# Shorter VectorE pieces in the page loop, the samples' mixing behind the fourth output product, and the first eight experts from the grid's corner

## The chip, the cores and the metric

The kernel runs on one core of a Trainium2 chip. The metric is the device time of one execution in microseconds (us). The engines are TensorE (PE, with its weight loads PEld), VectorE (DVE), ScalarE (ACT), GpSimd (POOL) and SyncE (SP); each runs its own program, and they meet at semaphores. Data comes from HBM through 16 DMA engines that all queues share.

## The reference, cut to what matters

One inference step of a two-layer decoder: a prompt of 256 tokens and 8 samples with one new token each, all in fp32.

```python
def trunk_layer(x, ...):
    h = rmsnorm(x, norm_mix)
    proj = h @ w_in
    ya = ssd_branch(...)                  # Mamba-2 scan, gated, normed, projected
    yb = mla_branch(...)                  # latent attention; samples read 2048 past tokens from pages
    x = x + (ga * ya + gb * yb) @ w_out
    x = x + peer(rmsnorm(x, norm_ffn), peer_wq, peer_keys, peer_u, peer_v)

def peer(h, ...):                         # per token and each of 8 heads
    q = (tb @ wq).reshape(blk, PEER_HEADS, PEER_D_KEY)
    sc1, i1 = top_k(q[..., :128] . keys[:, 0], 16);  sc2, i2 = top_k(q[..., 128:] . keys[:, 1], 16)
    cand = sc1[..., :, None] + sc2[..., None, :]      # a 16 x 16 grid of sums
    sc, sel = top_k(cand, 16);  idx = cidx[sel]       # 16 experts of 16384
    return sum of softmax(sc) * gelu(u[idx] . tb) * v[idx]
```

## The kernel before

A loop in registers runs the two layers. In each, PE, ACT and DVE follow an order written out by hand; PE passes results to ACT through a ring of four PSUM banks (`wide`) and to DVE through another (`aux`). A full ring holds PE back.

A layer has four stages. *Projections and scan* (to 217 us in the first layer). *Page loop*, 217 to 336: 16 halves (`HALVES`), a sample's 2048 tokens in two halves each. In every half PE multiplies scores (`half_scores`), transposes and weighs the pages (`half_turns`, `half_values`), and ACT takes the exponential of the scores whose maximum DVE found. Between these, tables such as `PROMPT_PIECES` put pieces of the prompt's attention and of the scan's projection: the gate's norm `y_sums`, `y_inverse`, `y_normed`; masked scores `prompt_scores`, their maxima and `prompt_probs`.

*Junction*, 336 to 373: PE multiplies the mixed branches with w_out, four blocks of 256 columns for each of the two prompt tiles of 128 tokens (`out(k, t)`), and DVE adds them to x. Among them stand the mixing of the samples' halves, the samples' value heads (`sample_heads`), their latent product (`sample_mla_parts`, `sample_mla`) and output (`out_samples`). Once tile 0 is complete, ACT sums its squares, DVE makes the normed rows `hp[0]`, PE transposes them, and multiplies the queries of heads 0 and 1 (`queries`) and their scores against the keys (`scores`). DVE picks the experts: `best_experts(u)` in 17 pieces for unit u, where a unit is one tile and one head; for unit 0 the numbers of the first eight experts are worked out as soon as they are known (`first_eight`).

*Expert loop*, 373 to 1060: 264 slots (`SLOTS`), 16 per unit. A slot is a gather of 128 rows of 8 KB, 1.05 MB, issued by POOL from the expert numbers `idx` into a ring of 8 places (`RING`). For slot n DVE multiplies the u half with the tokens (`inputs`, L1823), ACT takes the gelu (L2195), DVE builds a diagonal of the weights (`diagonal(n - 1)`, L1832, behind `inputs(n)`), and PE multiplies it with the v half into PSUM (`outputs`, L1218), which frees the place for gather n + 8. The first gathers also wait until their places in SBUF, used by earlier stages, are free: the fifth of them until the samples' output products are done. PE's first outputs wait until DVE has added all of tile 1 and the samples to x, since the outputs' banks are the ones of the ring. Into the slots `STEPS` puts the queries and scores of the next units, and ACT copies these out two slots later (`STEPS.get(n - 2)`), in a fixed place between two gelus. DVE takes up to three pieces of the next unit's `best_experts` a slot.

SP loads the weights. The query weights of four heads (`spare`, a ring block, `early`, another block, 1 MB each) wait for the places that the latent product reads, L2354.

## Time and profile before

| | us |
|---|---|
| median of 3 runs (lowest, highest) | 2122.85 (2122.74, 2126.36) |
| profiled execution, span | 2118.6 |
| what lies around the span (median less span) | 4.25 |
| first layer: first gather issued | 373.20 |
| first layer: PE's first slot outputs | 392.19 |
| second layer: first gather issued | 1421.66 |

The second layer's times are those of the first plus 1048.46 us. Over the span PE is busy 78%, DVE 69%, ACT 23%, POOL 32% (mostly the time in which it writes descriptors of gathers), and the DMA engines moved 749 MB. A timeline row gives the start, the busy time, and in brackets how long the engine had been idle before and what ended that. A share of the DMA engines near 1.00 means that all sixteen were busy.

### The profile page before, as it was taken

The page shows a single profiled execution, that of the slowest core. Times are in us where ns is not written, and L with a number is a line of the kernel's source. Part 1 is how long each engine was busy: PE and PEld are TensorE (multiplying, and loading weights), DVE is VectorE, ACT ScalarE, POOL GpSimd, SP SyncE. Part 2 cuts the span into 40 slices and gives each one's busy share as a digit, 9 for nine tenths or more (in the row PEclk, how much of TensorE's full clock was granted, in tenths as well). Part 3 has the DMA queues.
Part 4 walks back from the last instruction along what each step waited for, and adds up shares of the span by engine and source line. Part 5 has one row for each costly group of instructions (what it writes and reads, how often), then busy time and mean ns, then how long its engine had stood idle before and what let it go on. Part 6 is the DMA issues. An engine that isn't in the chain of part 4 may idle for free. (4 is left out here: it accounts for less than half of the span.)

```text
span 2118.6 us, 30049 instructions
## 1 busy us (share of the span) xinstructions
PE 1662.1 (78%) x10874; PEld 845.5 (40%) x10874; DVE 1452.1 (69%) x3622; ACT 487.8 (23%) x1411; POOL 670.6 (32%) x614
## 2 busy tenths in 40 slices
PE   7999999878787666666789998997777876676665
PEld 6888667523332111111168876773332421111111
DVE  3557543878778878878736565447877878887786
ACT  2246211211111221111222542112121112111112
POOL 0011000444454444444300110004454444444442
PEclk9999999977887676766799999999787876667668
DMA  5458896999999999999844688969999999999997
GB/s 203 149 203 301 288 382 258 365 411 420 419 413 420 403 419 421 420 417 417 361 177 159 215 319 280 387 240 407 404 420 412 421 419 399 421 421 420 412 417 307
DMA packets 135936, 749.04 MB, mean 354 GB/s; under 512 B 16611, under 2 KB 17100, under 8 KB 57298
## 3 DMA queue, kind: packets, MB, share of 16 engines
q0 software_dynamic: 84640, 588.54, 68.0%
q1 hardware_dynamic: 51138, 158.48, 20.7%
q8 instruction: 88, 1.44, 0.3%
q14 instruction: 70, 0.57, 0.1%
HBM read 735.63 MB, written 11.52 MB: 353 GB/s over the span
## 5 line engine op out<-in xcount | busy, mean ns | idle before, releaser
L1218 PE MATMUL ps<-arena 64*64 64x512 f32 x4096 | 743.4, 826 | 388.5 <-DVE arena L1832 386.6
L2454 POOL DMA_INDIRECT arena<-in_peer_uv,arena x528 | 622.9, 1180 | 784.1 <-PE ps L1218 636.6
L1823 DVE CUSTOM_DVE_ANT_0 arena<-arena,h 128x1024 f32<-128x1024 f32 x512 | 627.3, 1225 | 247.8 <-DMA arena<-in_peer_uv,arena 242.0
L1218 PEld LDWEIGHTS ps<-arena 64*64 64x64 f32 x4096 | 139.8, 164 | 938.7 <-DVE arena L1832 891.5
L572 PE MATMUL ps<-ht_tok,wring 128*128 128x264 f32 (+1 forms) x1536 | 363.5, 395 | 2.7 <-DMA wring<-in_w_in 2.7
L2195 ACT ACTIVATE arena<-arena 128x1 f32<-128x1 f32 x528 | 105.8, 203 | 978.6 <-DVE arena L1823 977.4
L572 PEld LDWEIGHTS ps<-ht_tok,wring 128*128 128x128 f32 x1536 | 293.7, 194 | 72.7 <-issue 16.9
L1832 DVE TENSOR_SCALAR arena<-consts,arena 128x64 f32<-128x64 f32 (+1 forms) x528 | 164.7, 312 | 15.0 <-ACT arena L2195 14.8
L572 PE MATMUL ps<-arena,wring 128*128 128x264 f32 x256 | 63.9, 393 | 0.3 <-DVE arena L1533 0.3
L2431 POOL DMA_DIRECT2D nrow<-in_norm_ffn x2 | 1.1, 533 | 184.9 <-PE ps L922 184.9
L572 PE MATMUL ps<-arena,gate 128*128 128x256 f32 x256 | 58.9, 382 | 0.0
L2195 ACT ACT_TABLE_LOAD x40 | 51.3, 1283 | 0.7
L572 PE MATMUL ps<-wring,ht_tok 128*128 128x272 f32 (+2 forms) x192 | 44.8, 391 | 8.2 <-ACTq L1923 8.2
L572 PEld LDWEIGHTS ps<-arena,gate 128*128 128x128 f32 x256 | 47.2, 189 | 9.6 <-issue 3.4
L572 PEld LDWEIGHTS ps<-arena,wring 128*128 128x128 f32 x256 | 46.1, 190 | 8.3 <-DVE arena L1533 0.6
L2417 POOL DMA_DIRECT2D out<-h x16 | 8.6, 535 | 118.6 <-DVE h L1446 118.6
L1750 DVE MAX8 arena<-arena 128x8 f32<-128x128 f32 x136 | 33.0, 284 | 17.0 <-ACT arena L2172 15.8
L2385 POOL DMA_DIRECT2D out<-arena x2 | 1.0, 519 | 135.6 <-DVEq L1369 135.6
L2188 ACT ACT_TABLE_LOAD x34 | 43.6, 1283 | 0.8
L1823 DVE DVE_READ_ACCUMULATOR2_ANT arena<- 128x1 f32 x528 | 43.4, 82 | 0.0
L572 PEld LDWEIGHTS ps<-wring,ht_tok 128*128 128x128 f32 x192 | 35.7, 206 | 17.1 <-ACTq L1923 9.5
L2159 ACT COPY gate<-ps 128x264 f32<-128x264 f32 (+2 forms) x40 | 13.4, 335 | 124.2 <-PE ps L572 124.2
(373 smaller groups left out, 1796.7 us busy)
## 6 DMA issues: line engine op xcount, KB each, us to landing
arena<-in_pages SPq DMA_DIRECT2D x256, 272.0 KB, 5.0
wring<-in_w_in SPq DMA_DIRECT2D x36, 1024.0 KB, 4.9
arena<-in_peer_uv,arena POOLq DMA_INDIRECT x528, 12.8
h<-in_state_ssm POOLq DMA_DIRECT2D x16, 512.0 KB, 6.5
out<-h POOLq DMA_DIRECT2D x16, 512.0 KB, 6.4
wring<-in_w_ssm_proj SPq DMA_DIRECT2D x8, 1024.0 KB, 10.7
arena<-in_w_out SPq DMA_DIRECT2D x8, 1024.0 KB, 9.6
wring<-in_peer_wq SPq DMA_DIRECT2D x8, 1024.0 KB, 9.7
```

The source lines that it names most:

```text
L572: last = pe.matmul(dst, w(c), rhs(c), start=start and c == 0, stop=stop and c == chunks - 1)
L1218: last = pe.matmul(ps[to:to + 64, SUM_BANK[t] + i, :], diag[rows, n % DIAGS, 0:64], ring[rows, HOME[n % RING], cols], start=n in TILE_FIRS ...
L1750: last = dve.max(top[0:r, at[half]], halves[half])
L1823: dve.tensor_tensor_reduce(ring[:, HOME[k], 0:D_MODEL], ring[:, HOME[k], 0:D_MODEL], tokens, 1.0, 0.0, ALU.mult, ALU.add, dots[:, column(n ...
L1832: dve.tensor_scalar(diag[:, n % DIAGS, 0:outs], table[:, 0:outs], gel[:, column(n)], wexp[:, column(n)], ALU.mult, ALU.mult).then_inc(sem( ...
L2159: wide.emptied(act.copy(gate[:, 2 * hh + m, lo:hi], ps[:, b, 0:hi - lo]))
L2188: act.activation(w, w, ACT.Exp, accum_out=wsum[:, u % 2:u % 2 + 1]).then_inc(sem("experts_exp"), 1)
L2195: act.activation(gel[:, at:at + 1], dots[:, at:at + 1], ACT.Gelu).then_inc(sem("gelu_ready"), 1)
L2385: pool.dma_start(of_layer_out(o_convp, layer)[0, :, :], rawt[0:PAD, :]).then_inc(sem("conv_stores"), 16)
L2417: pool.dma_start(h1[b], places[b % PLACES]).then_inc(sem(f"state_store{b % PLACES}"), 16)
L2431: pool.dma_start(nrow[:, :], of_layer("norm_ffn", layer).partition_broadcast(P)).then_inc(sem("ffn_row_load"), 16)
L2454: pool.indirect_dma_start(ring[:, HOME[k], :], None, table, bass.IndirectOffsetOnAxis(ap=idx[:, TOPK * u + j:TOPK * u + j + 1], axis=0)).t ...
```

## The change

**Page loop.** `y_sums` moves to half 0, `y_inverse` and `y_normed` go in pieces into halves 1 to 3. The mask is added and the row maximum taken in one instruction, so the reductions go. The probabilities come four heads at a time. ACT loads the exponential's table once early, and keeps a copy of the samples' latent rows (`lat_kept`). A block of zeros joins the constants (64 KB).

```diff
 PROMPT_PIECES.update({
-    0: [("keys", (1,))], 1: [("keys", (3,)), ("y_sums", ())], 2: [("vv", (1,)), ("scores", (0, 0))],
+    0: [("keys", (1,)), ("y_sums", ())], 1: [("vv", (0,))], 2: [("vv", (1,)), ("scores", (0, 0))],
     5: [("turns", (0, 0, 0)), ("turns", (0, 0, 1))], 6: [("values", (0,))],
     10: [("turns", (1, 0, 0)), ("turns", (1, 0, 1))], 11: [("values", (1,)), ("ssm_first", (5,))],
     14: [("mla", (0,)), ("mla", (1,))], 15: [("mla", (4,)), ("mla", (5,))],
 })
 PROMPT_LATER.update({
-    0: [("keys", (2,))], 1: [("vv", (0,))], 2: [("scores", (0, 1))],
+    0: [("keys", (2,))], 1: [("keys", (3,))], 2: [("scores", (0, 1))],
     5: [("scores", (1, 0))], 6: [("scores", (1, 1))], 10: [("turns", (1, 1, 0)), ("turns", (1, 1, 1))],
     14: [("mla", (2,)), ("mla", (3,))], 15: [("mla", (6,)), ("mla", (7,))],
 })
-PROMPT_PROBS = {4: 0, 9: 1}
+PROMPT_PROBS = {4: [(0, 0)], 5: [(0, 1)], 8: [(1, 0)], 9: [(1, 1)]}
 SSM_LOADS = {10: 2, 12: 3}
 PROMPT_EXPS = {
     3: [("exp", 0, range(0, 4))], 4: [("exp", 0, range(4, 8))],
...
+                            last = dve.tensor_tensor_reduce(sc[:, hh, 0:width], ps[:, b, 2 * P * k:2 * P * k + width], mask, 1.0, -3e38, ALU.add, ALU.max,
+                                                            amax[:, hh:hh + 1])
+                        aux.emptied(last)
 
                     def prompt_maxima(t):
 
                         dve.wait_ge(sem("aux_free"), 4 + aux.n)
-                        then(dve.tensor_reduce(amax, sc[:, :, 0:P * (t + 1)], AX.X, ALU.max))
                         dve.tensor_scalar(anm, amax, -SCALE, None, ALU.mult).then_inc(sem("scores_max"), 1)
 
-                    def prompt_probs(t):
+                    def prompt_probs(t, q):
 
                         width = P * (t + 1)
-                        dve.wait_ge(sem("scores_exp"), t + 1)
-                        then(dve.reciprocal(ainv, asum))
```

**Junction.** PE runs the four output products of tile 0 one behind the other; mixing, value heads and latent product go behind. The squares are summed per block of 256 columns, the normed rows and their turns come in halves, and the first query product is split to start with the first half.

```diff
+                    marks["wq_block"] = state["n"]
+                    pe.wait_ge(sem("mixed"), 1)
+                    out(0, 0)
...
+                    out(1, 0)
+                    out(2, 0)
+                    marks["x", 0] = aux.n
...
                     out(3, 0)
-                    marks["x", 0] = aux.n
-                    sample_heads()
-                    sample_mla_parts()
-                    pe.wait_ge(sem("ph_ready"), 1)
...
+                    samples_mixed()
+                    first_rows(0)
+                    samples_turned()
+                    first_rows(1)
                     queries(0, 0, 0, P)
                     queries(0, 1, 0, P)
                     scores(0, (0,))
-                    queries(1, 0, 0, P)
+                    sample_heads()
+                    out(0, 1)
+                    sample_mla_parts()
+                    out(1, 1)
                     sample_mla()
-                    queries(1, 1, 0, P)
-                    out(0, 1)
-                    scores(1, (0,))
-                    out(1, 1)
+                    out(2, 1)
                     pe.wait_ge(sem("mixed"), 2)
                     out_samples(0)
                     out_samples(1)
-                    out(2, 1)
+                    out(3, 1)
...
+                    for k in range(3):
+                        act.wait_ge(sem("aux_free"), 4 + marks["out", k, 0])
+                        last = partial_squares(k)
+                    last.then_inc(sem("px0_squares"), 1)
+                    act.wait_ge(sem("aux_free"), 4 + marks["out", 3, 0])
+                    partial_squares(3).then_inc(sem("px0_squares"), 1)
+                    act.wait_ge(sem("px0_squares_mean"), 1)
+                    act.wait_ge(sem("px0_squares"), 2)
+                    act.activation(st[:, 48:49], st[:, 57:58], ACT.Sqrt, scale=1.0 / D_MODEL, bias=st[:, 45:46]).then_inc(sem("px0_root"), 1)
```

**First experts and slots.** The first eight experts come from the 8 x 8 corner of the grid (`first_experts`), the other eight from the whole grid. The queries of head 1 move into slots 1 and 2, its scores into slot 3, the second tile's turned rows one slot later, the queries of head 2 to slots 12 and 13. DVE's `best_experts(1)` begins at slot 7, four pieces a slot.

```diff
     steps = {}
+    steps[1] = [("queries", 1, 0, 0, P)]
+    steps[2] = [("queries", 1, 1, 0, P)]
+    steps[3] = [("scores", 1, (0,))]
     for first in range(3):
-        steps[7 + first] = [("rows", first)]
+        steps[8 + first] = [("rows", first)]
     for hh in range(2, P_HEADS):
         begun = TOPK * (hh - 2) - (2 if hh == P_HEADS - 1 else 0)
-        at = (2, 6, 10) if hh > 2 else (11, 12, 14)
+        at = (2, 6, 10) if hh > 2 else (12, 13, 14)
         steps[begun + at[0]] = [("queries", hh, 0, 0, TOKENS)]
         steps[begun + at[1]] = [("queries", hh, 1, 0, TOKENS)]
...
+                        for k in range(2):
+                            at = [slice(TOPK * half + 8 * k, TOPK * half + 8 * k + 8) for half in range(2)]
+                            for half in range(2):
+                                last = dve.max(top[:, at[half]], halves[half])
+                            then(last)
+                            for half in range(2):
+                                last = dve.max_index(topi[:, at[half]], top[:, at[half]], halves[half])
+                            then(last)
+                            dve.tensor_scalar(topf[:, at[0]], topi[:, at[0]], layer_off[:, 1:2], None, ALU.add)
+                            dve.tensor_copy(topf[:, at[1]], topi[:, at[1]])
+                            width = 8 * (k + 1)
+                            sums = cand[:, 0:width * width]
+                            then(dve.tensor_tensor(sums.rearrange("p (i j) -> p i j", i=width), bc(top[:, 0:width], 2, width),
+                                                   bc(top[:, TOPK:TOPK + width], 1, width), ALU.add))
+                            if k == 1:
+                                then(dve.match_replace(sums, ctop[:, 0:8], sums, -3e38))
+                            eight = slice(8 * k, 8 * k + 8)
+                            then(dve.max(ctop[:, eight], sums))
+                            then(dve.max_index(ctopi[:, eight], ctop[:, eight], sums))
+                            expert_numbers(k, width)
+                            if k == 0:
+                                for half in range(2):
+                                    last = dve.match_replace(halves[half], top[:, at[half]], halves[half], -3e38)
+                                then(last)
...
                     out(0, 1)
+                    out(1, 1)
                     ahead = best_experts(1)
-                    for _ in range(10):
-                        next(ahead)
-                    out(1, 1)
-                    for half in range(2):
-                        copy4(hp[2][:, half * 512:(half + 1) * 512])
 
                     def late_tiles(n):
 
-                        if n == 1:
+                        if n == 0:
+                            sample_gated()
+                        elif n == 1:
                             out(2, 1)
                         elif n == 2:
+                            for half in range(2):
+                                copy4(hp[2][:, half * 512:(half + 1) * 512])
+                        elif n == 3:
+                            out(3, 1)
+                        elif n == 4:
                             for half in range(2):
                                 b = aux.read()
                                 xs = x[0:SAMPLES, 2, half * 512:(half + 1) * 512]
                                 aux.emptied(dve.tensor_tensor(xs, xs, ps[0:SAMPLES, b, :], ALU.add))
-                        elif n == 3:
-                            out(3, 1)
-                        elif n == 5:
+                        elif n == 6:
                             px_mean(1, slice(46, 48))
-                        elif n == 6:
+                        elif n == 8:
...
                             weights(u)
-                        for _ in range(0 if n < 4 else 3):
+                        for _ in range(0 if n < 7 else 4 if n < 11 else 3):
                             next(ahead, None)
```

**Queues.** SP loads the first head's query weights (`wq_latents`) once the newest scores are out, where it waited for the mixing; the other four loads still wait for the latent product. POOL's gathers 6 and 7 wait for the second sum and for the last product.

PE in the junction, before: `out(2, 0)` (first row), the turn of the mix, `out(3, 0)`, L934 value heads, L958 latent pieces, L581 turned rows of tile 0, L572 the queries of head 0, L1102 its scores, the queries of head 1, and far below the two sums and the last output product, ahead of the slots' outputs L1218.

```order
L572 MATMUL ps<-arena,gate 128x256 [waits aux_free,wout2_load]
...
L581 MATMUL ps<-consts,h 128x128 [waits wide_free]
...
L572 MATMUL ps<-arena,gate 128x256 [waits aux_free,wout3_load]
...
L934 MATMUL ps<-arena 64x8 [waits wide_free]
...
L958 MATMUL ps<-wring,ht_tok 32x512 [waits wide_free]
...
L581 MATMUL ps<-consts,h 128x128 [waits aux_free,ph_ready]
...
L572 MATMUL ps<-ht_tok,latents 128x128 [waits wide_free,latents_load,aux_free]
...
L1102 MATMUL ps<-arena,gate 128x128 [waits wide_free,keys_load]
...
L572 MATMUL ps<-ht_tok 128x128 [waits wide_free,spare_load]
...
L1163 MATMUL ps<-h,consts 8x512 [waits aux_free] x2
...
L572 MATMUL ps<-arena,gate 128x256 [waits aux_free]
...
L1218 MATMUL ps<-arena 64x512 [waits diag_ready,aux_free]
```

And after: `out(3, 0)`, L1132 the mixing, turned rows and the mix's turn, the queries in halves, scores, value heads, `out(0, 1)`, latent pieces; at the end the sums, the outputs of slots 0 and 1 and the first queries of head 1.

```order
L577 MATMUL ps<-arena,gate 128x256 [waits aux_free,wout3_load]
...
L1132 MATMUL ps<-h,fwd 32x256 [waits wide_free,lat_kept,sample_mix]
...
L586 MATMUL ps<-consts,h 128x128 [waits aux_free,ph_ready]
...
L586 MATMUL ps<-consts,h 128x128 [waits wide_free]
...
L577 MATMUL ps<-ht_tok,latents 128x128 [waits aux_free,wide_free,latents_load]
...
L1118 MATMUL ps<-arena,gate 128x128 [waits wide_free,keys_load]
...
L941 MATMUL ps<-arena 64x8 [waits wide_free]
...
L965 MATMUL ps<-wring,ht_tok 32x512 [waits wide_free]
...
L1189 MATMUL ps<-h,consts 8x512 [waits aux_free] x2
...
L1243 MATMUL ps<-arena 64x512 [waits diag_ready,aux_free]
...
L1243 MATMUL ps<-arena 64x512 [waits diag_ready]
...
L577 MATMUL ps<-ht_tok 128x128 [waits wide_free,spare_load]
```

The scores of head 0 stand ahead of the value heads and the latent product, and the queries of head 1 behind the outputs of slot 1.

ACT at the first slots, before: L2188 the exponents of unit 0, L2195 gelus, L1926 the squares of tile 1 and the samples, L1933 their root.

```order
L2188 ACTIVATE arena<-arena 128x16 [waits experts_shifted]
L2195 ACT_TABLE_LOAD
L2195 ACTIVATE arena<-arena 128x1 [waits rows_dotted] x5
L1926 ACTIVATE h,st<-x 128x1024 [waits aux_free]
L1926 ACTIVATE h,st<-x 128x1024
L2195 ACTIVATE arena<-arena 128x1 [waits rows_dotted]
L1933 ACT_TABLE_LOAD
L1933 ACTIVATE st<-st 128x2 [waits px1_squares_mean]
L2195 ACT_TABLE_LOAD
L2195 ACTIVATE arena<-arena 128x1 [waits rows_dotted] x4
```

After: L2281 gelus of slots 0 to 3, L2245 copies of head 1's queries out of PSUM, L2004 squares, L2011 root, L2258 copy of head 1's scores.

```order
L2281 ACTIVATE arena<-arena 128x1 [waits rows_dotted] x4
...
L2245 COPY gate<-ps 128x128 [waits wide_full]
L2281 ACTIVATE arena<-arena 128x1 [waits rows_dotted]
L2004 ACTIVATE h,st<-x 128x1024 [waits aux_free]
...
L2245 COPY gate<-ps 128x128 [waits wide_full]
L2281 ACTIVATE arena<-arena 128x1 [waits rows_dotted]
L2011 ACT_TABLE_LOAD
L2011 ACTIVATE st<-st 128x2 [waits px1_squares_mean]
L2258 COPY arena<-ps 128x256 [waits wide_full]
L2281 ACT_TABLE_LOAD [waits scores_out]
L2281 ACTIVATE arena<-arena 128x1 [waits rows_dotted] x5
```

Between the gelus of slots 3 and 6 now stand three copies that wait for PE, and a second table load as before.

DVE at the first slots, before: L1869 the adds of the samples, L1823 a slot's dot product, L1832 a diagonal, then pieces of unit 1's experts from L1771, the last of which, L1796, writes its numbers ahead of the norm of tile 1 (L1705, L1707).

```order
L1869 TENSOR_TENSOR x<-x,ps 8x512 [waits aux_full] x2
L1823 ISA arena<-arena,h 128x1024 [waits slot3_loads]
...
L1832 TENSOR_SCALAR arena<-consts,arena 128x64 [waits gelu_ready]
L1771 MAX_INDEX arena<-arena 128x8
...
L1793 TENSOR_REDUCE arena<-arena 128x32 [waits vector_steps]
L1700 TENSOR_SCALAR st<-st 128x2 [waits px1_squares,vector_steps]
L1823 ISA arena<-arena,h 128x1024 [waits slot6_loads]
...
L1796 SCALAR_TENSOR_TENSOR arena<-arena 128x16
L1705 RECIPROCAL st<-st 128x2 [waits px1_root]
L1707 SCALAR_TENSOR_TENSOR h<-x,st,nrow 128x1024 [waits vector_steps]
```

After: L1949 the adds, L1902 dot products of slots 5 to 7, L1911 diagonals, L1765 the mean, L1833 the first piece of unit 1, L1770 and L1772 the norm, L1875 the numbers.

```order
L1949 TENSOR_TENSOR x<-x,ps 8x512 [waits aux_full] x2
L1902 ISA arena<-arena,h 128x1024 [waits slot5_loads]
...
L1911 TENSOR_SCALAR arena<-consts,arena 128x64 [waits slots_used,gelu_ready]
L1902 ISA arena<-arena,h 128x1024 [waits slot6_loads]
...
L1911 TENSOR_SCALAR arena<-consts,arena 128x64 [waits slots_used,gelu_ready]
L1765 TENSOR_SCALAR st<-st 128x2 [waits px1_squares]
L1902 ISA arena<-arena,h 128x1024 [waits slot7_loads]
...
L1911 TENSOR_SCALAR arena<-consts,arena 128x64 [waits slots_used,gelu_ready]
L1833 MAX arena<-arena 128x8 [waits scores_out]
...
L1772 SCALAR_TENSOR_TENSOR h<-x,st,nrow 128x1024 [waits vector_steps]
...
L1911 TENSOR_SCALAR arena<-consts,arena 128x64 [waits slots_used,gelu_ready]
L1875 SCALAR_TENSOR_TENSOR arena<-arena 128x16
```

All 17 pieces of unit 1 have moved behind the diagonal of slot 6, and the norm of tile 1 stands between them.

## Rows read from the trace of the kernel before

**Rows 1.** Windows: stretch, busy us by engine, PEclk (1.00 full), DMA share, GB/s.
```profile
746.00:1046.00 300.00, 192.65 (x952) 33.74 (x944) 234.62 (x621) 46.20 (x150) 139.44 (x119) 0.68 1.01 419
```

**Rows 2.** PE's waits in 216:337: who for whom; total us, times, longest.
```profile
PE ps L581 <- ACT h L2111: 3.9, 5, 1.6
PE ps L581 <- DVE arena L1570: 2.3, 2, 1.7
PE ps L893 <- DVE arena L1557: 1.2, 1, 1.2
```

**Rows 3.** Windows of 1 us in the page loop (columns as in rows 1).
```profile
238.00:239.00 1.00, 1.00 (x10) 0.78 (x8) 0.00 (x0) 0.00 (x0) 0.00 (x0) 0.50 0.87 335
...
244.00:245.00 1.00, 1.00 (x8) 0.87 (x5) 0.74 (x3) 0.00 (x1) 0.00 (x0) 1.00 1.07 329
```

**Rows 4.** POOL timeline: start, us, operation [idle before <-releaser]; DMA: us to landing.
```profile
373.20 1.01 POOL L2454 DMA_INDIRECT arena<-in_peer_uv,arena  x1 [35.96 <-DVE arena L1734]
...
445.69 1.49 POOL L2454 DMA_INDIRECT arena<-in_peer_uv,arena  x1 [5.10 <-PE ps L1218]
...
arena<-in_peer_uv,arena POOLq DMA_INDIRECT x1, 5.5
```

**Rows 5.** PE, then DVE timeline of the junction (columns as in rows 4).
```profile
337.22 0.38 PE L581 MATMUL ps<-consts,h 128*8 128x128 f32 x2 [1.20 <-DVE h L1670]
...
344.82 0.64 PE L1124 MATMUL ps<-h,fwd 128*32 128x256 f32 x8
...
354.77 0.42 DVE L1695 TENSOR_TENSOR x<-x,ps 128x256 f32<-128x256 f32 x1 [3.49 <-PE ps L572]
...
366.22 0.49 DVE L1750 MAX8 arena<-arena 128x8 f32<-128x128 f32 x2 [5.40 <-ACT arena L2172]
```

**Rows 6.** SP timeline; page, part 6: issues, KB each, us to landing.
```profile
359.07 0.33 SPq L2354 DMA_DIRECT2D ht_tok<-in_peer_wq  x1
...
wring<-in_peer_wq SPq DMA_DIRECT2D x8, 1024.0 KB, 9.7
```

**Rows 7.** PE timeline, junction and first slots (columns as in rows 4).
```profile
370.97 3.63 PE L572 MATMUL ps<-arena,gate 128*128 128x256 f32 x16
...
378.45 3.67 PE L1065 MATMUL ps<-arena,gate 128*32 128x256 f32 x64
...
385.72 1.88 PE L1163 MATMUL ps<-h,consts 128*8 128x512 f32 x4
...
392.19 3.66 PE L1218 MATMUL ps<-arena 64*64 64x512 f32 x32 [0.93 <-DVE x L1695]
...
403.83 3.69 PE L1218 MATMUL ps<-arena 64*64 64x512 f32 x16 [3.00 <-DVE arena L1832]
```

**Rows 8.** DVE timeline, first slots (columns as in rows 4).
```profile
377.25 0.48 DVE L1750 MAX8 arena<-arena 128x8 f32<-128x128 f32 x2
...
382.91 0.42 DVE L1695 TENSOR_TENSOR x<-x,ps 128x256 f32<-128x256 f32 x1
...
389.17 1.27 DVE L1869 TENSOR_TENSOR x<-x,ps 8x512 f32<-8x512 f32 x2
...
391.51 0.30 DVE L1832 TENSOR_SCALAR arena<-consts,arena 128x64 f32<-128x64 f32 x1
...
397.44 0.69 DVE L1793 TENSOR_REDUCE arena<-arena 128x32 f32<-128x512 f32 x1
...
399.89 2.48 DVE L1707 SCALAR_TENSOR_TENSOR h<-x,st,nrow 128x1024 f32<-128x1024 f32 x2
...
422.24 1.23 DVE L1823 CUSTOM_DVE_ANT_0 arena<-arena,h 128x1024 f32<-128x1024 f32 x1 [1.04 <-DMA arena<-in_peer_uv,arena]
...
427.84 0.49 DVE L1750 MAX8 arena<-arena 128x8 f32<-128x128 f32 x2 [2.48 <-ACT arena L2172]
...
453.39 1.23 DVE L1823 CUSTOM_DVE_ANT_0 arena<-arena,h 128x1024 f32<-128x1024 f32 x1 [0.80 <-DMA arena<-in_peer_uv,arena]
```

**Rows 9.** ACT timeline: a table load (columns as in rows 4).
```profile
396.11 1.28 ACT L1933 ACT_TABLE_LOAD   x1
```

225 lines of the change are left out of this document (130 added, 95 removed).

## The prediction

> **What bounds the kernel now.** I read the windows of the stages first, then who waits for whom, then the timelines of the engines around the seam between the page loop and the expert loop. The second layer repeats the first 1048.5 us later, so all is worked for the first layer and doubled. In the expert loop the DMA engines are full [rows 1]: a gathered slot of 1.05 MB lands every 2.5 us (at 419 GB/s) whatever the engines do, so its end is set by when the stream of gathers starts and by the gaps in it. Before it PE sets the pace; in the page loop it waits for 7.4 us [rows 2], and one of these waits costs more: the granted clock is at 0.50 of full (1.2 GHz) until 244.0 us [rows 3], from 237.4, where PE comes back from the wait of 1.2 us for the masked scores [rows 2]. So I ask of each edit when it lets a slot land, and where the stream runs dry behind it.
>
> The places to see are these. The first gather is issued at 373.20 us, lands 5.5 us later because nothing else is moving [rows 4], and slot 16 lands at 422.2, slot 27 at 453.4 [rows 8]. PE begins the slots' outputs at 392.19 [rows 7]; I call that moment R. Slot 16 needs the second unit's expert numbers; from slot 24 on the gathers wait for PE's outputs, hence for VectorE, which at 427.84 stood 2.48 us for the third unit's scores [rows 8]. From there to gather 27 (445.69, [rows 4]) are 17.85 us of VectorE and PE in turn.
>
> **The page loop.** Fusing the mask with the row maximum takes away separate reductions, the gate's reciprocals and products are spread over three halves, and the probabilities come in two portions. Removed: PE's waits for VectorE, 2.3 and 1.2 us, the 1.6 us of one wait for ScalarE that was itself behind a VectorE reduction [rows 2], and half of the 6.6 us at half clock, 3.3 us. That is 8.4 us if all goes. The ends are 10.7 (all 7.4 of the waits and the clock) and 4.1 (the clock falls anyway, and 1.0 us comes back because pages, which arrive about a microsecond before use late in the loop, arrive too late). I take 7.4, the 8.4 less that 1.0. The fused instruction isn't in this stage's trace. The slots' dot product is of its kind, 1.23 us for 1024 columns [rows 8], so for 256 it costs between 0.3 (its share) and 1.23 (if none of it hangs on the columns); I take 0.4, at which eight of them cost what the copies and adds cost before. The upper end would cost up to 6 us of VectorE a tile, about half of it beside PE's work; it lies within the second rival.
>
> **The junction.** The mixing of the samples, four pieces of 0.6 us [rows 5], leaves the place ahead of the third output product: 2.3 us. The wait of 1.20 before the first product [rows 5] goes behind it: 0.8. From the last add (354.77) to the first maximum (366.22) are 11.45 us [rows 5]; with three quarters of the squares done early, the row product and the turns in halves, and the samples' heads and latent product no longer ahead, I walk it as 8.9: 2.6. Together 5.7, so the first scores come 13.1 us earlier. The 8x8 grid shortens scores to first numbers from 6.7 to about 3.7 us. The first gather would go out near 357.2 instead of 373.2. At nothing I cost the 64 KB of constants (start of the program) and the early load of the first query weights, into DMA time that stands idle.
>
> **Why 16 us earlier doesn't mean 16 us saved.** Four loads of query weights (1 MB each) still wait for the samples' latent product [rows 6]. Before, they filled DMA time ahead of the first gather; now they are issued near 359 us, with the gathers. A load that shares takes 9.7 us [rows 6]. Gathers and loads together are 8 MB, some 20 us: slots 0 to 2 land near 363, 368 and 373.
>
> The next term is gather 4. It waits for the first of PE's two sums, which stand behind the whole second tile. From the scores' end (352.7) PE runs the sample heads 1.0, four products at 3.63, the latent pieces 1.9 and 1.9, the sample products 3.67 [rows 7] and one sum, half of 1.88: 24.0 us, at 376.7. With 0.3 for the queue and 5.5 to land [rows 4], slot 4 is there at 382.5. VectorE then spends 1.23 on its dot product, 0.3 on a diagonal and 1.27 on the two adds that release PE [rows 8]: R = 385.3, 6.9 earlier than before. If the four loads went wholly ahead of the gathers, slot 2 would land at 376 instead of 373, the copies that the sums need would come later, and R would be 388.4; that is the upper end. I take 385.3, since 9.7 us for a shared load means an even share.
>
> The Trainium skill, "DMA: Bandwidth & Descriptors", section "Queues, rings and completion order", says that each DMA engine takes turns between the queues that have work, a packet at a time. By that rule the end at 388.4, and with it the 2140 below, would not occur; the row of shared loads agrees with it, though none here shows four loads queued beside the gathers.
>
> **After R.** The change puts serial steps here. The second head's queries now run behind the outputs of slots 1 and 2, and ScalarE reads them between the activations of slots 3, 4 and 5. Diagonal 4 needs activation 4, which stands behind that copy. PE has idled since the sums, some 7 us, so I expect it at half clock (as in [rows 3], and as the two slots at 403.83 that took 3.69 us for 16 products, twice the 3.66 for 32 at 392.19 [rows 7]). Two slots 3.7, the queries 1.8 at full clock (16 products of 128 columns, half of the 3.63 for 256) and longer while the clock is at half, copy and activation 0.5: diagonal 4 at R + 7 (R + 4.5 at full clock). The next query product, the copy, activation 5: R + 10. Then a table load of 1.28 [rows 9], the root, the scores' copy, another load: diagonal 6 at R + 13.5. Only now may VectorE start on the second unit's experts: ten pieces 5.6 us (377.25 to 382.91), seven more 3.4 with three of 0.69, the norm product 2.5 that stands between them, and dot product and diagonal of four slots, 1.5 each [rows 8]: 17.5 us. The numbers are there at R + 31 = 416.3. Before, they were there just ahead of the norm product at 399.89 [rows 8], R + 7.5. Gather 16 goes out at 416.6 and lands, the stream having run dry, 5.5 us later at 422.1. Before it was 422.2: the whole lead is gone.
>
> Behind that, the third unit's queries now start after slot 12 instead of 11. Diagonal 12 comes at R + 34.5 (ScalarE's two table loads for the exponents are ahead of it); two products of 3.7, three slots, scores and copy: the third unit's first maximum at R + 47 (46.6 at full clock, 48.6 at half), 432.3 against 427.84. VectorE stands there some 10 us instead of 2.48. Gather 27 follows 17.85 us later, at 450.2, and lands at 455.7, with nothing ahead of it in the DMA engines; before, 453.4. From slot 28 on both run at the DMA's pace. **Sum:** 2.3 us more per layer, 4.6 in all.
>
> **How it stands to the runs.** The profiled execution spans 2118.6 us, 4.25 under the median of 2122.85; what lies around the span is not touched, so I add 4.6 to the median: **2127.5 us**. Of this kernel, 0.2% (4.2 us) is about what a measurement can tell from no change.
>
> **Rivals.**
> - *Full clock behind R.* PE doesn't drop, diagonal 4 is there at R + 4.5, the maximum at R + 43.5 = 428.8; gather 27 lands at 452.1, 1.2 earlier per layer: 2120.5. For it: PE was at full clock at 392.19. Against: it had idled 0.93 us then, and would idle some 7 now. The Trainium skill, "TensorE: Matmul & The Clock Gate", section "What's actually happening", has the lower clock as the state at rest, which activity releases; by it this rival would not occur, and the two slots at 403.83 agree.
> - *The page loop gives less (the change doesn't do what it says there).* 4.1 instead of 7.4: R and all behind it 3.3 later, 5.6 per layer: 2134; with the loads ahead of the gathers, 3.1 more each: 2140. For it: the loop's pages arrive just in time.
> - *Faster: the stream doesn't run dry at slot 16.* From R on VectorE's own work up to the second unit's numbers is 22 us (seven slots, 17 pieces, the norm product). If ScalarE's answers wait nowhere, the numbers come at R + 21 to 22, slot 16 lands near the line 382.5 + 12 x 2.5 = 412.5, and the third unit's maximum at 422.3 instead of 427.84; gather 27 lands 7.7 earlier: 2107. It decides if diagonals 4 and 6 come within 1.5 us of their dot products. A page loop at its upper end (R = 382.0) with full clock gives 2114, also faster.
>
> **Chances.** Forecast 0.50 (its own range 2121 to 2135, a little more than half of it above 2127.1); full clock 0.12 (no change); page loop short 0.16 (slower); faster 0.22. So slower 0.44, within 0.2% 0.34, faster 0.22. The range that leaves out no more than 2 in 10 is 2110 to 2138: 0.12 below, where the stream never runs dry, 0.07 above.
>
> **What would show it.** Right: PE's outputs beginning near 385; activation 4 waiting for PE's query product; a stretch before slot 16 in which the DMA engines stand idle for some 9 us; VectorE waiting about 10 us for the third unit's scores; no half clock in the page loop. Wrong: gather 16 issued before 408, or the DMA share at 1.0 from the first gather on; a page loop less than 4 us shorter; the four loads finished before the first gather.

## The result, and the profile after

The changed kernel takes **2144.85 us** (median of 4 runs, 2141.06 to 2145.44) against 2123.14 us of the kernel before on the same chip: ratio **1.0097**, 95% interval 1.0084 to 1.0110, so 21.7 us slower. The prediction said 2127.5, in 2110 to 2138: the direction held, the size didn't. The profiled execution has a span of 2143.5 us (before 2118.6): 24.9 us more.

In what follows L1243 is the slots' output product (L1218 before), L1902 VectorE's dot product over a slot (L1823), L1911 its diagonal (L1832), L1833 the first maximum of a unit's scores (L1750), L2281 ScalarE's activation of a slot (L2195), L2544 the gathers (L2454). R is the start of the slots' outputs, as in the prediction. Times inside a layer are those of layer 0.

The windows first (stretch, busy us by engine, PEclk, DMA share, GB/s), to be read beside [rows 1]:

```profile
746.00:1046.00 300.00, 193.51 (x976) 35.69 (x972) 235.18 (x624) 50.35 (x157) 142.42 (x121) 0.68 1.01 415
388.00:416.00 28.00, 19.52 (x118) 8.66 (x122) 18.61 (x55) 7.25 (x18) 8.46 (x8) 0.74 0.91 354
416.00:463.00 47.00, 41.79 (x210) 20.00 (x206) 32.75 (x89) 8.39 (x27) 18.54 (x16) 0.77 0.80 307
463.00:513.00 50.00, 36.57 (x212) 13.64 (x204) 37.46 (x96) 11.12 (x31) 26.74 (x23) 0.80 1.01 418
```

The long stretch of the expert loop is what it was, full at 415 GB/s. What is new lies ahead of 463: the DMA engines move 307 GB/s from 416 to 463, where the kernel before, from 422 to 453, moved 409. Slot 27 lands at 462.45 instead of 453.37, and the rest of the layer runs behind it at the DMA's pace (the last slot 8.4 us later).

The junction did what it was to do. PE, VectorE and POOL (start, us, operation, [idle before <-releaser]), against [rows 4, 5]:

```profile
330.85 3.73 PE L577 MATMUL ps<-arena,gate 128*128 128x256 f32 x16 [0.46 <-DVE gate L1615]
...
358.83 1.01 POOL L2544 DMA_INDIRECT arena<-in_peer_uv,arena  x1 [27.22 <-DVE arena L1786]
...
371.89 0.94 POOL L2544 DMA_INDIRECT arena<-in_peer_uv,arena  x1 [8.29 <-PE ps L1072]
...
418.83 1.68 POOL L2544 DMA_INDIRECT arena<-in_peer_uv,arena  x1 [11.33 <-DVE arena L1875]
...
455.17 1.95 POOL L2544 DMA_INDIRECT arena<-in_peer_uv,arena  x1 [4.63 <-PE ps L1243]
```

The first gather goes out at 358.83, 14.4 us ahead of [rows 4]. Gather 16 then finds POOL idle for 11.33 us, waiting for the second unit's numbers, and goes out at 418.83. A lead of 14 us has become a delay within 60 us.

SP issues the four loads of query weights among the first gathers (answering [rows 6]):

```profile
361.02 0.33 SPq L2442 DMA_DIRECT2D ht_tok<-in_peer_wq  x1
...
362.57 0.34 SPq L2449 DMA_DIRECT2D wring<-in_peer_wq  x1
```

PE around R, and in the third unit's preparation (answering [rows 7]):

```profile
378.05 1.88 PE L1189 MATMUL ps<-h,consts 128*8 128x512 f32 x4 [1.06 <-DVE h L1278]
...
387.99 3.69 PE L1243 MATMUL ps<-arena 64*64 64x512 f32 x16 [8.06 <-DVE x L1949]
391.61 2.66 PE L577 MATMUL ps<-ht_tok 128*128 128x128 f32 x16
...
413.38 1.89 PE L586 MATMUL ps<-consts,h 128*128 128x128 f32 x6
...
425.68 4.48 PE L577 MATMUL ps<-ht_tok,wring 128*128 128x264 f32 x16
```

VectorE, from the slots' first dot products to gather 27 (answering [rows 8]), and ScalarE at R (answering [rows 9]):

```profile
380.32 1.23 DVE L1902 CUSTOM_DVE_ANT_0 arena<-arena,h 128x1024 f32<-128x1024 f32 x1 [2.33 <-DMA arena<-in_peer_uv,arena]
...
385.30 1.23 DVE L1902 CUSTOM_DVE_ANT_0 arena<-arena,h 128x1024 f32<-128x1024 f32 x1 [3.19 <-DMA arena<-in_peer_uv,arena]
...
386.67 1.27 DVE L1949 TENSOR_TENSOR x<-x,ps 8x512 f32<-8x512 f32 x2
...
394.71 0.32 DVE L1911 TENSOR_SCALAR arena<-consts,arena 128x64 f32<-128x64 f32 x1 [4.88 <-ACT arena L2281]
...
401.09 0.31 DVE L1911 TENSOR_SCALAR arena<-consts,arena 128x64 f32<-128x64 f32 x1 [1.85 <-ACT arena L2281]
...
418.40 0.17 DVE L1875 SCALAR_TENSOR_TENSOR arena<-arena 128x16 int32<-128x16 f32 x1
...
430.72 0.31 DVE L1911 TENSOR_SCALAR arena<-consts,arena 128x64 f32<-128x64 f32 x1 [3.81 <-ACT arena L2281]
...
437.77 0.49 DVE L1833 MAX8 arena<-arena 128x8 f32<-128x128 f32 x2 [6.40 <-ACT arena L2258]
...
462.48 1.23 DVE L1902 CUSTOM_DVE_ANT_0 arena<-arena,h 128x1024 f32<-128x1024 f32 x1 [0.17 <-DMA arena<-in_peer_uv,arena]
```

```profile
394.31 0.27 ACT L2245 COPY gate<-ps 128x128 f32<-128x128 f32 x1 [12.51 <-PE ps L577]
394.47 0.21 ACT L2281 ACTIVATE arena<-arena 128x1 f32<-128x1 f32 x1
```

These rows are the story of a layer. VectorE waits for each of the first slots to land: 3 at 380.3, 4 at 385.3, 5.0 us apart. Behind slot 4 come the two adds that release PE, which has stood still for 8.06 us and starts again at half clock (16 products in 3.69 us, where [rows 7] has 32 in 3.66). The diagonal at 394.71 has waited 4.88 us for an activation that stands on ScalarE behind the copy of the second head's query product (394.31). The second unit's numbers come at 418.40, 30.4 us behind R. The third unit's scores come at 437.77, after two waits of 3.81 and 6.40 us.

And the page loop, from the first scores to the first output product: the kernel before, then the changed one (columns as above), and PE's waits in it after (total us, times, longest), against [rows 2]:

```profile
218.39:337.44 119.05, 110.34 (x1417) 79.25 (x1417) 55.11 (x137) 24.31 (x82) 1.07 (x2) 0.97 0.93 334
```

```profile
216.49:330.85 114.36, 108.93 (x1415) 77.68 (x1414) 51.70 (x153) 24.96 (x84) 0.54 (x1) 0.99 0.93 338
```

```profile
PE ps L577 <- DVE arena L1558: 1.4, 1, 1.4
PE ps L586 <- DVE arena L1596: 1.0, 1, 1.0
PE ps L586 <- ACT h L2190: 0.8, 2, 0.5
PE ps L989 <- DMA arena<-in_pages: 0.7, 2, 0.4
```

It is 4.7 us shorter: 3.3 less idle and 1.4 less busy. Of the idle, 0.7 is the wait ahead of the first output product (0.46 instead of 1.20), which the prediction booked under the junction. So the page loop itself gave 4.0 us, not 7.4. The traces of the runs below bear that out: this stretch takes 113.0 to 114.8 us in all their layers with the new page loop and 117.9 to 120.6 in those with the old one.

### The profile page after: what moved, and what is told of

It reads as the page before. It is cut to its first block and busy times, and to the rows that moved or that the text cites. A ratio compares the mean times of both kernels' runs of the same rounds, so it can differ in the third digit from the quotient of the medians.

```text
span 2143.5 us, 30131 instructions
## 1 busy us (share of the span) xinstructions
PE 1679.0 (78%) x10874; PEld 845.8 (39%) x10874; DVE 1446.0 (67%) x3676; ACT 491.9 (23%) x1427; POOL 668.8 (31%) x614
## 5 line engine op out<-in xcount | busy, mean ns | idle before, releaser
L1243 PE MATMUL ps<-arena 64*64 64x512 f32 x4096 | 758.2, 840 | 403.8 <-DVE arena L1911 387.3
L2544 POOL DMA_INDIRECT arena<-in_peer_uv,arena x528 | 620.9, 1176 | 816.2 <-PE ps L1243 663.3
L1902 DVE CUSTOM_DVE_ANT_0 arena<-arena,h 128x1024 f32<-128x1024 f32 x512 | 627.3, 1225 | 253.6 <-DMA arena<-in_peer_uv,arena 248.0
L1243 PEld LDWEIGHTS ps<-arena 64*64 64x64 f32 x4096 | 141.8, 167 | 954.0 <-DVE arena L1911 886.3
L2281 ACT ACTIVATE arena<-arena 128x1 f32<-128x1 f32 x528 | 105.7, 203 | 990.3 <-DVE arena L1902 988.9
L1911 DVE TENSOR_SCALAR arena<-consts,arena 128x64 f32<-128x64 f32 (+1 forms) x528 | 165.2, 313 | 45.8 <-ACT arena L2281 45.5
L577 PEld LDWEIGHTS ps<-arena,wring 128*128 128x128 f32 x256 | 46.1, 190 | 11.1 <-DVE arena L1558 3.2
L2245 ACT COPY gate<-ps 128x264 f32<-128x264 f32 (+2 forms) x40 | 13.4, 335 | 146.5 <-PE ps L577 146.5
L1902 DVE DVE_READ_ACCUMULATOR2_ANT arena<- 128x1 f32 x528 | 43.8, 83 | 0.0
L1833 DVE MAX8 arena<-arena 128x8 f32<-128x128 f32 x128 | 31.0, 284 | 13.8 <-ACT arena L2258 12.8
```

The costliest lines, as they stand in the source:

```text
L577: last = pe.matmul(dst, w(c), rhs(c), start=start and c == 0, stop=stop and c == chunks - 1)
L1243: last = pe.matmul(ps[to:to + 64, SUM_BANK[t] + i, :], diag[rows, n % DIAGS, 0:64], ring[rows, HOME[n % RING], cols], start=n in TILE_FIRS ...
L1833: last = dve.max(top[0:r, at[half]], halves[half])
L1902: dve.tensor_tensor_reduce(ring[:, HOME[k], 0:D_MODEL], ring[:, HOME[k], 0:D_MODEL], tokens, 1.0, 0.0, ALU.mult, ALU.add, dots[:, column(n ...
L1911: dve.tensor_scalar(diag[:, n % DIAGS, 0:outs], table[:, 0:outs], gel[:, column(n)], wexp[:, column(n)], ALU.mult, ALU.mult).then_inc(sem( ...
L2245: wide.emptied(act.copy(gate[:, 2 * hh + m, lo:hi], ps[:, b, 0:hi - lo]))
```

## The experiments

The theory after the result: (a) the page loop gives some 4 us a layer; (b) the four loads, which now share the DMA engines with the first gathers, set slot 4 and so R; (c) the serial steps behind R cost the rest. The rivals: the page loop itself costs (its pages late), or the grid or the junction does, or the wait for ScalarE alone. Each ratio is to the kernel before, run beside it; its median moved between 2122.15 and 2124.56 from one experiment to another, so differences of 2 or 3 us between two experiments say nothing.

**The page loop alone**, on the kernel before. Its core:

```diff
-    0: [("keys", (1,))], 1: [("keys", (3,)), ("y_sums", ())], 2: [("vv", (1,)), ("scores", (0, 0))],
+    0: [("keys", (1,)), ("y_sums", ())], 1: [("vv", (0,))], 2: [("vv", (1,)), ("scores", (0, 0))],
...
-PROMPT_PROBS = {4: 0, 9: 1}
+PROMPT_PROBS = {4: [(0, 0)], 5: [(0, 1)], 8: [(1, 0)], 9: [(1, 1)]}
```

> The kernel before with the page loop's part alone (pieces over three halves, fused mask and maximum, probabilities in two portions, early exponential table); junction and slots as before. In the changed kernel the stretch from the loop's first scores to the first output product is 4.7 us shorter, 0.8 of which is the junction's own edit. Theory: these 3.9 us per layer pass through to the end, since nothing else in the kernel before stands against an earlier start: about 2115. Rival: the page loop's pieces only move the waits, and the gain in the changed kernel came from elsewhere: 2123. By the recorded prediction's own 7.4 us per layer it would be 2108.

Measured 2117.09 us, ratio 0.9972 (0.9960 to 0.9984): 5 us faster. The stretch above takes 113.89 us in the first layer and 114.75 in the second, before 119.05 and 117.92; the first gather goes out at 369.79, 3.4 us ahead of [rows 4]. The prediction's 7.4 a layer falls, and so does the rival in which the new page loop costs.

The two layers of this one execution also show what the clock does behind R. PE's first six row turns of the second tile, in the first layer and in the second:

```profile
404.05 1.91 PE L582 MATMUL ps<-consts,h 128*128 128x128 f32 x6
...
1457.77 1.59 PE L582 MATMUL ps<-consts,h 128*128 128x128 f32 x6
```

The granted clock of the 10 us around them is 0.50 in the first layer and 0.97 in the second, and the third unit's first maximum comes at R + 40.0 and at R + 35.5. The instructions are the same, so 4.5 us a layer can lie between two executions of one kernel, and a single profile shows one of the two cases.

**The changed kernel without its page loop** (the same lines, undone):

> The changed kernel with the page loop's part put back as it was; junction, slots and grid stay changed. Theory: the page loop's part gives 3.9 us per layer and passes through: 8 us more than the changed kernel, about 2150. Rival by the recorded prediction's term: 7.4 us per layer, 2157. Rival: it gives nothing once the rest is changed, about 2142.

Measured 2154.97, ratio 1.0147 (1.0116 to 1.0178): 10.1 us slower than the changed kernel, 5 a layer. PE's waits of the old loop are back:

```profile
PE ps L586 <- ACT h L2181: 3.9, 5, 1.6
PE ps L586 <- DVE arena L1593: 2.3, 2, 1.7
```

By the medians of the two runs the page loop is worth 2.5 to 5 us a layer, under what was forecast.

**The 8x8 grid alone**, on the kernel before:

```diff
-                    for _ in best_experts(0):
-                        pass
+                    first_experts()
```

> The kernel before with the 8x8 corner of the grid alone. The first gather goes out 2.9 us earlier (near 370.3 instead of 373.2). Theory: R hangs on PE's chain (products, sums) and not on the first slots, so R stays within 1 us of 392.2, slots 0 to 7 land earlier and slot 16 as before: no change, 2123. Rival: the earlier stream passes through, 2.9 us per layer, 2117.

Measured 2122.55, ratio 0.9999 (0.9984 to 1.0014). The first gather goes out at 368.71 instead of 373.20, R comes at 390.13 instead of 392.19, and the end doesn't move. Of both, 1.65 us lie ahead of the junction, where the edit changes nothing: the grid brings the first gather 2.8 us forward and R 0.4. This is the prediction's main point in one run: an earlier first gather is worth nothing by itself.

**The changed kernel with the slots' part as before**: the second head's queries and scores on PE and ScalarE ahead of the slots, expert pieces from slot 4 on.

```diff
-    steps[1] = [("queries", 1, 0, 0, P)]
-    steps[2] = [("queries", 1, 1, 0, P)]
-    steps[3] = [("scores", 1, (0,))]
...
+                    queries_out(1, 0, 0, P)
+                    queries_out(1, 1, 0, P)
+                    scores_out(1, (0,))
```

> The changed kernel with the slots' part put back: queries and scores of head 1 ahead of the first outputs on PE, ten pieces of unit 1 ahead of slot 0 on VectorE, the steps 7 to 14 as before; page loop, junction and 8x8 grid stay changed. Theory: the slots' order is what loses, so R (PE's first slot output) lies near R of before less the 9 to 11 us that the earlier stages won, unless the load that the queries of head 1 need (issued near 357, sharing with gathers) holds PE: then some 9 us of that are lost again. 2101 without that wait, 2117 with it; gather 16 is not issued behind the numbers. Rival: the four loads beside the gathers are the loss whatever the slots' order is: then 2135 or more.

Measured 2128.77, ratio 1.0008 (0.9989 to 1.0027), 16 us better than the changed kernel; 2101 would have been the time if nothing waited. PE's row shows what did:

```profile
363.93 3.78 PE L574 MATMUL ps<-ht_tok 128*128 128x128 f32 x16 [5.01 <-DMA ht_tok<-in_peer_wq]
...
396.17 3.66 PE L1243 MATMUL ps<-arena 64*64 64x512 f32 x32 [0.51 <-DVE x L1700]
```

The queries of the second head now stand ahead of their weights, which share the DMA engines with the gathers: PE stands 5.01 us, drops to half clock (3.78 us for 16 products of 128 columns), and R is at 396.17. Still it is faster, since the second unit's numbers are there at 403.58.

**The same, with work that needs no weights put into that wait**: the second tile's first output product and the samples' latent product ahead of the second head's queries.

```diff
-                    queries(1, 0, 0, P)
+                    out(0, 1)
...
+                    queries(1, 0, 0, P)
...
-                    out(0, 1)
-                    scores(1, (0,))
...
+                    scores(1, (0,))
```

> The run with the slots' part put back, in which PE stood 5.0 us for the load of head 1's queries and then ran 6 us at half clock: now the product out(0, 1) and the samples' latent product stand ahead of those queries on PE, and VectorE reads in that order. All else as there (page loop, junction, 8x8 grid changed; slots as in the kernel before). Theory: PE no longer idles in the junction, R comes some 10 us earlier than there (near 386 against 396.2; before 392.2), gather 16 isn't issued behind unit 1's numbers, and the end moves with R: about 2110. Rival: loads that share hold the slots, R stays above 391 and the time above 2120.

Measured **2117.37**, ratio **0.9960** (0.9943 to 0.9978): faster than the kernel before and than the changed one. PE, VectorE and the window that answers the third one above:

```profile
385.81 6.22 PE L1243 MATMUL ps<-arena 64*64 64x512 f32 x40 [2.02 <-DVE x L1700]
```

```profile
393.22 0.17 DVE L1875 SCALAR_TENSOR_TENSOR arena<-arena 128x16 int32<-128x16 f32 x1
...
420.38 0.49 DVE L1833 MAX8 arena<-arena 128x8 f32<-128x128 f32 x2 [2.48 <-ACT arena L2258]
```

```profile
416.00:463.00 47.00, 33.52 (x204) 13.93 (x202) 34.01 (x100) 8.19 (x27) 21.32 (x19) 0.84 1.01 413
```

PE comes to R after 2.02 us of idle instead of 8.06, and is at half clock only in passing (0.50 from 388 to 390, 0.91 in the 2 us behind it; 40 products in 6.22 us). The numbers are 7.4 us behind R instead of 30.4, and the DMA share from 416 to 463 is 1.01 instead of 0.80. The profiled execution took 2108.1 us, 9 less than the median on which the ratio rests; its row turns ran at full clock (below).

This time can't be told from that of the page loop alone (2117.09, ratio 0.9972). From the first output product to R PE takes 54.91 us here and 54.75 in the kernel before: what the new junction and the grid win ahead of the first gather doesn't reach R. So the best version shows that the changed kernel's losses can be mended, not that its junction and grid gain anything.

**Three of the four loads later**, in the changed kernel, behind the outputs of slots 0 and 8:

```diff
+                    sp.wait_ge(sem("slots_used"), 1)
...
+                    sp.wait_ge(sem("slots_used"), 9)
```

> The changed kernel with three of the four late query-weight loads moved behind the outputs of slot 0 (one) and slot 8 (two); nothing else. They then run in the stretch in which the changed kernel's DMA engines are idle. Theory: shared loads set slot 4's landing (385.3) and so R (388.0); with one load instead of four beside the gathers slot 2 lands near 371, gather 4, issued at 371.9, lands near 378, and R comes near 381 to 382.5 (PE's sums end at 380): 6 us per layer to R and as much behind it, near 2133. Rival, the recorded prediction's: R is PE's chain to the sums plus a gather's 5.5 us: 385.3, 2.7 us per layer, 2139.

Measured 2128.94, ratio 1.0019 (1.0002 to 1.0036): 15.9 us better than the changed kernel. SP, then PE and VectorE:

```profile
361.96 0.33 SPq L2442 DMA_DIRECT2D ht_tok<-in_peer_wq  x1
384.97 0.33 SPq L2350 DMA_DIRECT2D wring<-in_peer_wq  x1
```

```profile
382.79 3.60 PE L1243 MATMUL ps<-arena 64*64 64x512 f32 x16 [3.04 <-DVE x L1949]
```

```profile
380.09 1.23 DVE L1902 CUSTOM_DVE_ANT_0 arena<-arena,h 128x1024 f32<-128x1024 f32 x1 [0.62 <-DMA arena<-in_peer_uv,arena]
...
412.47 0.17 DVE L1875 SCALAR_TENSOR_TENSOR arena<-arena 128x16 int32<-128x16 f32 x1
...
431.45 0.49 DVE L1833 MAX8 arena<-arena 128x8 f32<-128x128 f32 x2 [6.41 <-ACT arena L2258]
```

Slot 4 is there at 380.1 instead of 385.3, R at 382.79 instead of 387.99, and everything behind R keeps its distance (numbers at R + 29.7, and the same wait of 6.4 us for the third unit's scores). So the three loads are worth 8 us a layer there, and the chain behind R is a cost of its own. For a version with the four loads cut to an eighth of their columns there is no time.

**The same three loads late in the best version:**

> The run of the mended junction (slots' part put back, the product out(0, 1) ahead of head 1's queries) with the three late loads moved behind the outputs of slots 0 and 8, as in the run before. Theory: there the loads filled DMA time that nothing else could use, since PE's chain and not slot 4 set R (385.8); moved into the stretch in which the DMA engines are full, two of them cost 2.5 us each per layer: about 2127, with slots 2 to 4 landing some 5 us earlier and R within 2 us of before. Rival: loads beside the first gathers always cost, then R comes 3 us or more earlier and the time falls to about 2110.

Measured 2123.66, ratio 1.0005 (0.9991 to 1.0018): 6 us worse than without. There PE's own chain sets R (54.91 us behind the first output product in both runs), so the loads cost nothing early. Slot 27 lands at 453.5 instead of 445.4, but most of that is the clock. PE's first row turns, of the run without and of this one:

```profile
400.86 1.31 PE L583 MATMUL ps<-consts,h 128*128 128x128 f32 x6
```

```profile
402.01 1.89 PE L583 MATMUL ps<-consts,h 128*128 128x128 f32 x6
```

From 400 to 414 the mean granted clock is 0.98 in the one and 0.50 in the other, and the third unit's maximum comes at R + 34.6 and at R + 39.8: 5.2 of the 8.1 us at slot 27. The times say that moving the loads doesn't pay here; that it costs because they take from a full stretch is not shown. Where a load belongs hangs on what sets the end there.

**The second head's queries ahead of the slots, on PE alone** (in the changed kernel):

```diff
+                    queries(1, 0, 0, P)
+                    queries(1, 1, 0, P)
+                    scores(1, (0,))
...
-                        for step in STEPS.get(n, ()):
+                        for step in STEPS.get(n, ()) if n > 3 else ():
```

> The changed kernel with one change on PE alone: the queries and scores of head 1 run between the two sums and the first slot output, in the 8 us in which PE waits for the adds; ScalarE copies them out in the same places. Theory: VectorE's three waits for activations 4, 5 and 6 (4.9, 1.5 and 1.9 us) fall to under 1.5 in all, the numbers of unit 1 come near R + 23 instead of R + 30.6, gather 16 lands some 7 us earlier, and so does all behind: 2130. Rival: what sets the numbers is VectorE's own work (17 pieces, norm, slots), and the waits only hide it: under 2 us per layer, 2141 or more.

Measured 2135.64, ratio 1.0071 (1.0046 to 1.0095), between the theory's 2130 and the rival's 2141. The numbers come at R + 24.1, but R itself at 392.24 instead of 387.99: PE now waits for ScalarE's copy, which still stands behind the activations of the first slots:

```profile
391.09 1.22 PE L1118 MATMUL ps<-arena,gate 128*128 128x128 f32 x4 [4.97 <-ACT gate L2248]
```

**And ScalarE's copies ahead as well:**

```diff
+                        if n == 3:
+                            queries_out(1, 0, 0, P)
+                            queries_out(1, 1, 0, P)
+                            scores_out(1, (0,))
```

> The run with the queries of head 1 ahead of the slots' outputs on PE, and now ScalarE's three copies of them right behind the activation of slot 3, ahead of the squares. In the run before it the wait had only moved: PE stood 5.0 us for ScalarE's copy with the outputs behind it. Theory (ScalarE's place between the activations is what makes the step serial): VectorE's waits at diagonals 4 to 6 fall from 8.3 us to under 3, the numbers of unit 1 come near R + 25, gather 16 lands 5 to 6 us earlier than in the changed kernel: 10 us in all, near 2134. Rival (VectorE's own work of 17 pieces behind slot 7 sets it): within 3 us of the run before, about 2136 and more.

Measured 2133.79, ratio 1.0037 (1.0020 to 1.0053). PE's wait is gone and R comes at 389.02; behind R the expert pieces start no earlier than in the run before (R + 6), and of R + 30 R + 24 is left (numbers 413.02). The time is the one expected, but it also lies within the 3 us that the rival gave, so it doesn't part the two.

**And VectorE's expert pieces from slot 5 on instead of 7:**

```diff
-                        for _ in range(0 if n < 7 else 4 if n < 11 else 3):
+                        for _ in range(0 if n < 5 else 4 if n < 9 else 3):
```

> As the last, and VectorE's pieces of unit 1 begin at slot 5 instead of 7. Theory (serial chain from R to the numbers): the numbers come 3 to 5 us earlier again, near R + 21, gather 16 lands near 417 in the first layer and the DMA engines are idle under 3 us before it: near 2127. Rival: something else holds the third unit's first maximum (437.8 in the changed kernel) whatever slot 16 does: then gather 27 moves by under 2 us against the last run.

Measured 2137.4, ratio 1.0053 (1.0036 to 1.0069): no gain, though the numbers came at R + 19.3 and slot 16 landed 3.2 us earlier. VectorE shows where it went:

```profile
404.10 2.48 DVE L1775 SCALAR_TENSOR_TENSOR h<-x,st,nrow 128x1024 f32<-128x1024 f32 x2
...
419.25 0.31 DVE L1914 TENSOR_SCALAR arena<-consts,arena 128x64 f32<-128x64 f32 x1 [5.31 <-ACT arena L2284]
...
434.48 0.49 DVE L1836 MAX8 arena<-arena 128x8 f32<-128x128 f32 x2 [6.40 <-ACT arena L2261]
```

The third unit is a second chain: VectorE's norm of the second tile (404.10), PE's turns of the rows at half clock, ScalarE's copies and two table loads of 1.28 us, PE's queries of the third head. In the code the norm stands on VectorE beside slot 8, where it was before this edit. With more of the expert pieces ahead of it it starts at 404.10 instead of 402.19 in the run before, and the third unit's maximum comes at 434.48 instead of 431.32. So earlier numbers didn't bring this chain forward but pushed it back; that the norm's place is what holds it is read from the rows and the code, and wasn't tried by itself.

**Both cures in the changed kernel** (the copies ahead, and the loads late):

> The changed kernel with both mends: three late loads behind the outputs of slots 0 and 8, and head 1's queries ahead of the outputs with ScalarE's copies right behind the activation of slot 3. Theory: the two losses are in series (one sets R, the other what follows R), so they add: R near 383, numbers of unit 1 near R + 24, 5 us per layer under the run with the loads alone: about 2119. Rival: both act on the same wait, and the sum is no better than the loads alone, 2129.

Measured 2123.25, ratio 1.0000 (0.9988 to 1.0013), where adding the two gains (15.9 and 11.1) would have given 2118: they don't add in full. R is 384.02 instead of the 382.79 with the loads alone, since PE reaches the outputs straight from head 1's scores, and the numbers come at R + 26.3. Of the changed kernel's 21.7 us the two repairs give back 21.6, but no gain is left from the page loop and the junction.

## Why the prediction was wrong in size

Its own marks, step by step, for layer 0:

| mark | predicted | measured | added by this step |
|---|---|---|---|
| R | 385.3 | 388.0 | +2.7 |
| second unit's numbers | 416.3 | 418.4 | -0.6 |
| third unit's first maximum | 432.3 | 437.8 | +3.4 |
| slot 27 landed | 455.7 | 462.5 | +1.3 |

Together 6.8 us more than the 2.3 of the sum, so 9.1 in layer 0. In layer 1 the distance to the kernel before grows by 16.4 at the last slot. In the profiled execution the page loop starts 1.9 us earlier than before, ahead of all that the change touches (between 216.3 and 220.1 in all the traces), and that hides part of the loss in the first row: counted from the loop's start R is 4.6 us late, 3.4 by the page loop and 1.2 by the step to slot 4. So two terms carry most of the miss in layer 0, the page loop's gain (3.4) and the way from the second unit's numbers to the third unit's maximum (3.4).

**The page loop: mis-sized.** The mechanism was right: the clock no longer falls at 238 to 244 [rows 3], and the three waits of [rows 2] shrink. But I took the sum of the removed waits and of the clock's share, less 1.0 for pages, for the gain. New waits took the place of those removed: 1.4 us for the gate's normed pieces (L1558), which the change moved into later halves, 1.0 for the probabilities (L1596) and 0.7 for pages. And PE's busy time fell by 1.4 us, not by the clock's 3.3. The rival with 4.1 us has the number that came, not the reason: it let the clock fall anyway.

**The junction: right in its steps, but it doesn't reach R.** From the first output product to the first maximum 23.8 us instead of 28.8: 5.0, where the prediction's 5.7 held 0.8 for the wait ahead of it. From the maximum to the first numbers 3.8 us, forecast 3.7. But R stands 57.14 us behind the first output product, where the kernel before has 54.75.

**The four loads: right as a mechanism, wrong at the step to R.** Slots 0 to 2 landed at 364.5, 370.3 and 375.3, forecast 363, 368 and 373. The step that failed is the next one: "With 0.3 for the queue and 5.5 to land". Gather 4 went out at 371.89, earlier than the 376.7 of the prediction (POOL waited for the samples' first output product, L1072, not for the sum), yet landed at 385.3, 13.4 us later instead of 5.8, since slots 3 and 4 were still behind the loads. That the two errors nearly cancel at R is luck. The 5.5 us of [rows 4] belong to a DMA that is otherwise idle, and the prediction's own count of 8 MB said it would not be. From slot 4 to R the forecast steps held (2.7 us). The late loads showed what the sharing is worth: 8 us a layer, where the prediction had R wait for PE's sums.

The Trainium skill, "DMA: Bandwidth & Descriptors", section "Queues, rings and completion order", says that a DMA engine takes turns between its queues by the packet. The trace agrees: slots 1 to 4 landed 5.0 us apart (5.8 for the first) while the loads ran, and 2.5 apart afterwards. The end of the range in which the loads go wholly ahead of the gathers did not come.

**Behind R: right up to the second unit's numbers, too short after that.** Diagonals 4 and 6 came at R + 6.7 and R + 13.1, forecast R + 7 and R + 13.5; the numbers at R + 30.4, forecast R + 31; and slot 16 landed at 424.96, forecast 422.1. The rival "full clock behind R" fell with the first row at R, "the stream doesn't run dry" with the 8.7 us between slot 15 (416.22) and slot 16. The wait of some 10 us for the third unit's scores came as 3.81 and 6.40. From the numbers to the third unit's maximum the prediction left 16 us; it took 19.4, and this is the second step that failed. The row turns (1.89 us for six) and the slots' outputs beside them ran at half clock, which I had put at R only, while the DMA engines stood half idle:

```profile
412.00:418.00 6.00, 6.00 (x25) 1.92 (x17) 5.76 (x14) 0.70 (x2) 0.00 (x0) 0.50 0.43 180
418.00:425.00 7.00, 7.00 (x32) 2.30 (x31) 5.37 (x14) 4.36 (x10) 4.34 (x4) 0.50 0.53 174
```

The first query product behind them (4.48 us at 425.68) still began there. How much of the 3.4 us is the clock is not shown. The run with earlier numbers showed that this chain doesn't hang on them alone.

From that maximum to slot 27 the step is 1.3 us too short: gather 27 took 7.3 us to land, not 5.5.

On the clock the Trainium skill, "TensorE: Matmul & The Clock Gate", section "What's actually happening", has the lower clock as the state at rest. The trace agrees: after 8.06 us without work PE restarts at half clock (0.50 from 388 to 392), and it is at full clock again some 5 us behind R (1.00 from 394 on), with the products running without a gap.

**The second layer.** The page loop and what follows cost 12.4 us there against 10.3 in the first (from the loop's start to the last slot), and between the layers another 4.0 us are lost. In the second layer slot 4 lands 28.0 us behind the first gather instead of 26.5, which is 1.5 of the 2.1. At the seam the last sample outputs run slower; PE's rows, of before and of after:

```profile
1046.64 6.73 PE L1221 MATMUL ps<-arena 128*8 128x512 f32 x12 [3.07 <-DVE arena L1832]
```

```profile
1055.99 9.97 PE L1246 MATMUL ps<-arena 128*8 128x512 f32 x16 [3.06 <-DVE arena L1911]
```

Both come after the same idle time. Slots 258 to 261, which these rows begin, take 9.90 us before and 10.99 after, at a mean granted clock of 0.85 and 0.73: 1.1 of the 4.0 us. Much of the rest is scatter: from the last slot's landing to the next page loop the other traces take 213.5 to 214.8 us, and these two, with 212.3 and 216.3, are the ends. Why the second layer loses more was not tried apart and stays open. The doubling of layer 0, which the prediction took as given, misses this.

## What to carry to other kernels

An earlier start of a transfer stream is worth only what keeps it fed: before moving it, list each later item that it waits for and whether that came forward too. A load that filled idle transfer time for nothing becomes a price when the stream moves over it, but only where landing times set the next engine's start. A wait of an in-order engine should stand where nothing behind it is urgent: the best version kept the new junction and put work that needs no weights into the wait for weights, and PE came to the slots with 2 us of idle behind it instead of 8. And before a difference between two profiles is given to an edit, compare the granted clock of the same stretch in both: here the third unit's scores moved by 4.5 us against R with the same instructions and half the clock.
